# Gathering the down and the up row of a pick together, as one row of 16 KB

## The chip, the core and the metric

One NeuronCore of a Trainium2 chip runs the whole program. Times are microseconds (us) of the device for one launch. The engines are TensorE (PE in the profile), VectorE (DVE), ScalarE (ACT), GpSimd (POOL) and SyncE (SP); PEld is TensorE's loading of weights. 16 DMA engines move data between HBM and SBUF. SyncE issues the loads of weights on one queue (`hardware_dynamic`), GpSimd the gathers on another (`software_dynamic`). Everything is float32.

## The reference

Two transformer blocks follow one another on 256 tokens of width 2048. The change touches one part of the first, `peer`: per token, 8 heads choose 16 of 16,384 experts each, and every chosen expert is a down row and an up row of 2048 numbers.

```python
def peer(x, w_query, sub_keys, expert_down, expert_up):
    ...
    expert_idx = jnp.take_along_axis(cand_i.reshape(T, H, K * K), best_pos, axis=-1)
    gates = jax.nn.softmax(best_s, axis=-1).astype(x.dtype)
    def block(args):
        xb, ib, gb = args
        u = expert_down[ib]
        act = jax.nn.gelu(jnp.einsum('td,thkd->thk', xb, u), approximate=False)
        vv = expert_up[ib]
        return jnp.einsum('thk,thkd->td', gb * act, vv)
    ...
```

Before it stand attention, retention and their projections; after it a final norm and the second block (a projection, attention, a recurrent branch, an output projection, 32 routed experts, a gate).

## The kernel before

The 256 tokens lie as two tiles of 128 partitions. A token has 8 x 16 = 128 chosen experts, so a tile has 128 picks and the kernel 256 (`PICKS`). A pick n takes, for every one of the tile's 128 tokens, that token's n-th expert: two indirect DMAs of GpSimd (lines 918 and 927), each with 128 rows of 8 KB, one row for each partition. VectorE multiplies the down row by the normalized input and sums it (the dot, line 2809; the profile shows it as CUSTOM_DVE_ANT_0 and a read of the accumulator). ScalarE makes the weight from it (lines 2009 and 2011) and, for three picks in four (`BY_PE`), a diagonal matrix (line 2017), with which TensorE adds the weighted up row to four PSUM banks (line 1570, four products, eight matmuls in the trace). Every fourth pick (`BY_DVE`, n % 4 == 3) VectorE adds to H itself (line 2567); that add stands behind the next pick's dot.

The loop over `TICKS` runs on each engine in program order. Beside tick n every engine does a list of other steps (`steps_beside_picks`): during the first tile's picks mainly the second tile's projections (lines 1181, 1069 and 1002 on TensorE), in the second tile's the first tile's share of the second block (line 1415). Their weights come in units of 1 MB with rows of 8 KB into four half slots in the lower half of `W`; SyncE loads a unit (line 764) when TensorE has used the one that was there (`w_used`).

Places of the gathered rows, 8 KB a partition each: three for down rows in the upper half of `W` (`DOWN_ROWS`, taken in turn), three for up rows (the last part of `W`, the two halves of `XS`) and, from pick 12 on, a fourth: the first half of `XT` in tile 0, the second in tile 1. GpSimd goes through the picks in order: it waits until the indices are there (`idx_ready`), then until the dot three picks before is done (`dotted`), issues the down gather, waits until the up place's earlier row is added (`added` or `added_dve`; for `XT`, at first, that the queries are used) and issues the up gather. The dot waits for its down row (`down_in`), the add for its up row (`up_in`). When the last pick's rows have landed, SyncE begins with weight units of 2 MB and rows of 16 KB (`WHOLE_AGAIN`), and so does the rest of the second block, whose experts' stage also has rows of 16 KB (line 1662 and others).

GpSimd writes the descriptors of its DMAs into an area that takes 16 KB of each SBUF partition by default.

Of the kernel before, what the change touches and what calls it, by code (L numbers as in the profile page):

```python
# [5 lines left out]
P = 128  # L6
D = 2048
T2 = 2
# [15 lines left out]
PICKS = T2 * P  # L24
# [9 lines left out]
W2_F, W2_RX, W2_RG = 3072, 3080, 4104  # L34

DOWN_ROWS = 3

# [65 lines left out]

def rows_of_up():

    rows, seen = [], {}
    for n in range(PICKS):
        spare = [3] if 12 <= n < P else [4] if n >= P else []
        ring = [1, 2, 0] + spare  # L110
        b = min(ring, key=lambda b: seen.get(b, (-1, 0))[0])
        earlier, count = seen.get(b, (None, 0))
        rows.append((b, earlier, count + 1))
        seen[b] = (n, count + 1)
    return rows

UP_ROWS = rows_of_up()
GROUPS = [(0, 0, 1), (0, 1, 1)] + [(g // 4, 2 * (g % 4), 2) for g in range(1, 8)]
# [265 lines left out]
def two_blocks(nc, A, consts, gains, turned_x, turned_keys, units_of_8, units_of_4, experts, out):  # L385
# [7 lines left out]
    with ctx:  # L393
        def sb(name, shape, dt=f32):
            return ctx.enter_context(nc.sbuf_tensor(name, shape, dt))

        def sem(name):
            return ctx.enter_context(nc.semaphore(name))

        H = sb("H", [P, T2, D])
        XT = sb("XT", [P, T2, D])
        XS = sb("XS", [P, T2, D])
# [14 lines left out]
        def const(name):  # L418
# [156 lines left out]
            sem(n) for n in ("best_ready", "gate_exp", "idx_ready", "gate_ready"))  # L575
        down_in = [sem(f"down_in{b}") for b in range(DOWN_ROWS)]
        up_in = [sem(f"up_in{b}") for b in range(5)]
        gathers = sem("gathers")
# [77 lines left out]
        def moving(half, e, k):  # L656

            return half_of(half, e)[:, :, k * DE:(k + 1) * DE]

        def down_row(n):  # L660

            b = n % DOWN_ROWS
            return W[:, 2 + b // 2, (b % 2) * D:(b % 2 + 1) * D]

        def up_row(n):

            b = UP_ROWS[n][0]
            return (W[:, 3, D:2 * D], XS[:, 0, :], XS[:, 1, :], XT[:, 0, :], XT[:, 1, :])[b]

# [76 lines left out]
        def _(sp):  # L746
# [70 lines left out]
            for i in range(INDEX["in2", 0, 0, 4], WHOLE_AGAIN):  # L817
                load(i)
            sp.wait_ge(down_in[(PICKS - 1) % DOWN_ROWS], 16 * ((PICKS - 1) // DOWN_ROWS + 1))
            load(WHOLE_AGAIN)  # L820
            sp.wait_ge(up_in[UP_ROWS[PICKS - 1][0]], 16 * UP_ROWS[PICKS - 1][2])
            load(WHOLE_AGAIN + 1)
# [66 lines left out]
        def _(pool):  # L889
# [11 lines left out]

            down_t, up_t = A["peer_expert_down"][0], A["peer_expert_up"][0]
            pool.wait_ge(w_used, INDEX["query", 0, 0, 0] + 1)
            pool.wait_ge(merged, 4)
            for n in range(PICKS):
                if n == 0:
                    pool.wait_ge(idx_ready, 1)
                elif n == 2:
                    pool.wait_ge(w_used, INDEX["query", 0, 0, 1] + 1)
                elif n == 8:  # L910
                    pool.wait_ge(idx_ready, 2)
                elif n in STARTS:
                    pool.wait_ge(idx_ready, STARTS.index(n) + 2)
                row = bass.IndirectOffsetOnAxis(idx_all[:, n // P, n % P:n % P + 1], 0)
                if n >= DOWN_ROWS:
                    pool.wait_ge(dotted, n - DOWN_ROWS + 1)
                pool.sem_inc(gathers, 1)
                pool.indirect_dma_start(down_row(n), None, down_t, row).then_inc(down_in[n % DOWN_ROWS], 16)  # L918
                b, earlier, _ = UP_ROWS[n]
                if earlier in BY_DVE:  # L920
                    pool.wait_ge(added_dve, DVE_COUNT[earlier] + 1)
                elif earlier is not None:
                    pool.wait_ge(added, PE_COUNT[earlier] + 1)
                elif b >= 3:
                    pool.wait_ge(w_used, INDEX[("query", 1, 15) if b == 4 else ("query", 0, 3, 3)] + 1)
                pool.sem_inc(gathers, 1)
                pool.indirect_dma_start(up_row(n), None, up_t, row).then_inc(up_in[b], 16)  # L927

# [35 lines left out]
        def _(pe):  # L964
# [595 lines left out]
            for n in range(TICKS):  # L1560
# [3 lines left out]
                if n in BY_PE:  # L1564
                    m = PE_COUNT[n]
                    b, _, count = UP_ROWS[n]
                    pe.wait_ge(up_in[b], 16 * count)
                    pe.wait_ge(diag_ready, m + 1)
                    for c in range(4):
                        mm = pe.matmul(bank[4 * (n // P) + c][:, :], DIAG[:, m % 4, :], up_row(n)[:, c * CH:(c + 1) * CH],  # L1570
                                       start=n % P == 0, stop=n % P == P - 2)
                    mm.then_inc(added, 1)
# [589 lines left out]
        def _(dve):  # L2162
# [397 lines left out]
            def add_weighed(n):  # L2560

                b, _, count = UP_ROWS[n]
                h, j = H[:, n // P, :], n % TOPK
                dve.wait_ge(weight_ready, DVE_COUNT[n] + 1)
                dve.wait_ge(up_in[b], 16 * count)
                dve.drain()  # L2566
                STT(h, up_row(n), wts[:, j:j + 1], h, ALU.mult, ALU.add).then_inc(added_dve, 1)  # L2567

            def keep_sum(t):

                dve.wait_ge(added, PE_COUNT[P * (t + 1)])
                dve.drain()
                for c in range(4):
                    h = H[:, t, c * CH:(c + 1) * CH]
                    total = TT(h, bank[4 * t + c][:, :], h, ALU.add)
                    if t == 0:
                        total.then_inc(added_rows, 1)
                if t == 0:
                    return
                n = PICKS - 1  # L2580
                b, _, count = UP_ROWS[n]
                dve.wait_ge(weight_ready, DVE_COUNT[n] + 1)
                dve.wait_ge(up_in[b], 16 * count)
                dve.drain()
                for pair in range(2):
                    for c in (2 * pair, 2 * pair + 1):
                        h = H[:, 1, c * CH:(c + 1) * CH]
                        STT(h, up_row(n)[:, c * CH:(c + 1) * CH], wts[:, n % TOPK:n % TOPK + 1], h, ALU.mult,
                            ALU.add).then_inc(added_rows, 1)
                    for c in (2 * pair, 2 * pair + 1):  # L2590
                        keep_turn2(1, c)
                dve.drain()
                dve.sem_inc(added_dve, 1)
# [206 lines left out]
            for n in range(TICKS):  # L2800
                if n < PICKS:
                    if n in choices:
                        coming, steps = choose(choices[n][0]), choices[n][1]
                    if n == FIFTH:
                        coming, steps = choose(5), 2
                    dve.wait_ge(down_in[n % DOWN_ROWS], 16 * (n // DOWN_ROWS + 1))
                    if n >= BATCH:
# [290 lines left out]
def by_expert(inputs):  # L3098
# [9 lines left out]
INPUTS = ["x", "attn_norm", "w_in", "attn_sinks", "w_attn_branch", "w_ret_branch", "w_out", "ffn_norm",  # L3108
          "w_peer_query", "peer_sub_keys", "peer_expert_down", "peer_expert_up", "final_norm", "p_2",
          "mix_norm_2", "w_in_2", "b_forget_2", "q_norm_2", "k_norm_2", "conv_w_2", "conv_b_2",  # L3110
# [29 lines left out]
```

## Time and profile before

| | us |
|---|---|
| median of 3 runs | 3192.83 (3190.8 to 3193.37) |
| the profiled execution | 3191.38 |
| its span, first to last instruction | 3189.6 |
| first gather issued, last dot begun | 505.1, 2327.0 |
| TensorE busy | 2901.2 (91%) |
| VectorE busy | 1240.2 (39%) |
| GpSimd busy | 707.2 (22%) |

The busy shares mix several stages: the first block up to the picks (to 505 us), the picks with work beside them (to 2330), the rest of the second block, the experts (2640 to 3030) and the gate. Each is read from its own stretch. A profile's line gives what an engine waited for in brackets; a chain of waits is followed back from the last instruction.

### The profile page before, as it was taken

How to read it: one execution, taken by the hardware profiler on the slowest of the kernel's cores; microseconds unless marked ns; L12 is line 12 of the kernel's file. 1: busy time of each engine (PE TensorE's matmuls, PEld its weight loads, DVE VectorE, ACT ScalarE, POOL GpSimd, SP SyncE). 2: the span in 40 equal slices, each digit the busy share in tenths (PEclk: the TensorE clock that was granted, in tenths of full speed). 3: DMA queues.
4: the chain of work that ended last, by engine and by line, in shares of the span. 5: the costliest groups of instructions: out<-in, count | busy, mean ns of one | idle time of the engine just before them, and what ended most of it. 6: DMA issues, size and time to landing. Idle time of an engine off the chain costs nothing.

```text
span 3189.6 us, 24153 instructions
## 1 busy us (share of the span) xinstructions
PE 2901.2 (91%) x7992; PEld 1288.3 (40%) x7992; DVE 1240.2 (39%) x1939; ACT 549.3 (17%) x1310; POOL 707.2 (22%) x657
## 2 busy tenths in 40 slices
PE   8999999899989989898688787787889999999999
PEld 3444444344444334343233333333344543333344
DVE  0201004545453443444765755654542232332220
ACT  1111001112121110111223211221222121000010
POOL 0000002323224222323444433433500010110000
PEclk9999999899999999999898888998999999999999
DMA  9877888999999999999999999999987789999972
GB/s 372 315 280 288 301 347 327 412 422 421 421 421 409 422 421 421 421 421 420 410 417 415 421 422 421 421 421 422 412 341 267 259 315 426 428 429 428 428 312 79
DMA packets 140820, 1208.77 MB, mean 379 GB/s; under 512 B 15617, under 2 KB 18225, under 8 KB 20145
## 3 DMA queue, kind: packets, MB, share of 16 engines
q1 hardware_dynamic: 66656, 670.13, 52.3%
q0 software_dynamic: 74064, 537.41, 40.8%
q8 instruction: 51, 0.84, 0.1%
q14 instruction: 49, 0.39, 0.0%
HBM read 1205.38 MB, written 2.10 MB: 379 GB/s over the span
## 4 chain that ended last, share of the span: by engine, by line
PE 47%; DMA 41%; issue 4%; DVE 4%; DVEq 2%; ACT 2%; POOL 0%; SPq 0%; ACTq 0%; POOLq 0%
DMA W<-in_peer_expert_down,big 32%; PE bank L1002 14%; DMA W<-experts 7%; PE bank L1570 7%; PE bank L992 6%; PE bank L1662 5%; PE bank L1181 4%; PE bank L1732 3%; DVE W L2809 2%; PE bank L1069 2%; DVEq L2566 2%; PE bank L1644 1%; PE bank L1686 1%; DMA XT<-in_peer_expert_up,big 1%; DMA W<-units_of 1%
## 5 line engine op out<-in xcount | busy, mean ns | idle before, releaser
L2809 DVE CUSTOM_DVE_ANT_0 W<-W,big 128x2048 f32<-128x2048 f32 x256 | 586.6, 2292 | 734.7 <-DMA W<-in_peer_expert_down,big 733.5
L918 POOL DMA_INDIRECT W<-in_peer_expert_down,big x256 | 343.7, 1343 | 1223.0 <-DVE small L2809 658.7
L1570 PE MATMUL bank<-XS,big 128*128 128x512 f32 x1024 | 473.0, 608 | 53.0 <-ACT big L2017 31.0
L1570 PE MATMUL bank<-XT,big 128*128 128x512 f32 x488 | 293.2, 757 | 188.5 <-ACT big L2017 160.8
L1570 PEld LDWEIGHTS bank<-XS,big 128*128 128x128 f32 x1024 | 195.4, 194 | 311.8 <-issue 274.1
L1002 PE MATMUL bank<-W,XT 128*128 128x512 f32 x672 | 293.9, 595 | 0.0
L2009 ACT ACTIVATE small<-small 128x1 f32<-128x1 f32 x256 | 51.9, 203 | 1257.7 <-DVE small L2809 1244.2
L1570 PEld LDWEIGHTS bank<-XT,big 128*128 128x128 f32 x488 | 115.9, 247 | 354.9 <-issue 243.0
L1662 PE MATMUL bank<-W,XS 128*64 128x512 f32 x1024 | 224.9, 593 | 5.2 <-DMA W<-experts 5.2
L992 PE MATMUL bank<-W,XT 128*128 128x512 f32 x480 | 212.7, 601 | 9.6 <-DMA W<-units_of 8.3
L927 POOL DMA_INDIRECT XS<-in_peer_expert_up,big x130 | 154.0, 1185 | 247.7 <-PE bank L1570 201.9
L1181 PE MATMUL bank<-W,XT 128*128 128x512 f32 x464 | 204.0, 592 | 1.7 <-ACT big L1818 1.7
L1002 PE MATMUL bank<-W,big 128*128 128x512 f32 x448 | 194.7, 593 | 1.7 <-ACT big L1800 1.0
L1002 PEld LDWEIGHTS bank<-W,XT 128*128 128x128 f32 x672 | 127.4, 191 | 153.7 <-issue 153.5
L1069 PE MATMUL bank<-W,XT 128*128 128x512 f32 x384 | 168.3, 592 | 1.7 <-DVE XT L2175 1.7
L2567 DVE SCALAR_TENSOR_TENSOR H<-W,small,H 128x2048 f32<-128x2048 f32 x61 | 143.4, 2351 | 5.7
L1415 PE MATMUL bank<-W,XT 128*128 128x512 f32 x320 | 144.0, 592 | 0.0
L992 PEld LDWEIGHTS bank<-W,XT 128*128 128x128 f32 x480 | 91.6, 193 | 121.2 <-issue 110.6
L1069 PE MATMUL bank<-W,big 128*128 128x512 f32 x320 | 140.1, 592 | 0.0
L1662 PEld LDWEIGHTS bank<-W,XS 128*64 128x64 f32 x1024 | 77.2, 137 | 149.8 <-issue 149.8
L1644 PE MATMUL bank<-big 128*128 128x512 f32 x272 | 130.6, 611 | 0.0
L1181 PEld LDWEIGHTS bank<-W,XT 128*128 128x128 f32 x464 | 87.1, 190 | 107.3 <-issue 106.7
(405 smaller groups left out, 2384.8 us busy)
## 6 DMA issues: line engine op xcount, KB each, us to landing
W<-units_of SPq DMA_DIRECT2D x102, 2048.0 KB, 8.3
W<-experts SPq DMA_DIRECT2D x68, 2048.0 KB, 17.1
W<-units_of SPq DMA_DIRECT2D x128, 1024.0 KB, 9.6
big<-experts SPq DMA_DIRECT2D x32, 2048.0 KB, 12.4
W<-in_w_in SPq DMA_DIRECT2D x32, 1024.0 KB, 12.3
W<-in_w_ret_branch SPq DMA_DIRECT2D x16, 1024.0 KB, 12.6
W<-in_w_out SPq DMA_DIRECT2D x16, 1024.0 KB, 11.8
W<-in_w_peer_query SPq DMA_DIRECT2D x16, 1024.0 KB, 11.6
```

The source lines that it names most:

```text
L918: pool.indirect_dma_start(down_row(n), None, down_t, row).then_inc(down_in[n % DOWN_ROWS], 16)
L927: pool.indirect_dma_start(up_row(n), None, up_t, row).then_inc(up_in[b], 16)
L992: mm = pe.matmul(bank[q % 4][:, :], xt(8 * half + k, 0), slot(u)[:, k, :], start=half == 0 and k == 0, stop=half == 1 and k == 7)
L1002: mm = pe.matmul(out, lhs(k), slot(i)[:, k, :], start=first and k == 0, stop=last and k == ks - 1)
L1069: mm = pe.matmul(bank[4 + c][:, :], lhs, slot(i, D)[:, 0, c * CH:(c + 1) * CH], start=first, stop=last)
L1181: mm = pe.matmul(bank[4 + c][:, :], xt(ks * j + k, 1), slot(i, width)[:, k, c * CH:(c + 1) * CH], start=j == 0 and k == 0, stop=ks * j + k ...
L1415: mm = pe.matmul(bank[c][:, :], lhs(k), slot(i, 1024)[:, k, c * CH:(c + 1) * CH], start=first and k == 0, stop=last and k == 1)
L1570: mm = pe.matmul(bank[4 * (n // P) + c][:, :], DIAG[:, m % 4, :], up_row(n)[:, c * CH:(c + 1) * CH], start=n % P == 0, stop=n % P == P - 2)
L1644: pe.matmul(bank[t][:, :], SELT[:, buf, t * P:(t + 1) * P], YS[:, n * CH:(n + 1) * CH], start=True, stop=True).then_inc(scat_mm, 1)
L1662: mm = pe.matmul(bank[2][lo:hi, :], XTE[:, p, 8 * half + k, lo:hi], moving(half, e, k), start=half == 0 and k == 0, stop=half == 1 and k == 7)
L2567: STT(h, up_row(n), wts[:, j:j + 1], h, ALU.mult, ALU.add).then_inc(added_dve, 1)
L2809: dve.tensor_tensor_reduce(out=down_row(n), in0=down_row(n), in1=HN[n // P], scale=1.0, scalar=0.0, op0=ALU.mult, op1=ALU.add, accum_out=d ...
```

## The change

The two tables of expert rows are laid down as one, `tables`, each row of which is an expert's down row and then its up row: 16 KB. The layout is made before the launch, with the other laid arrays. A pick is then one indirect DMA of 128 rows of 16 KB, into a place for both: place 0 and place 1 are the two upper slots of `W`, place 2 is `XS`, and place 3, from pick 12 on, is a spare row that lies between the two halves of `XT` together with the half that is free in that tile.
```diff
-DOWN_ROWS = 3
...
-def rows_of_up():
+def rows_of_picks():
...
-        spare = [3] if 12 <= n < P else [4] if n >= P else []
-        ring = [1, 2, 0] + spare
+        ring = [0, 1, 2, 3] if n >= 12 else [0, 1, 2]
         b = min(ring, key=lambda b: seen.get(b, (-1, 0))[0])
...
-        XT = sb("XT", [P, T2, D])
+        xt_and_row = sb("xt_and_row", [P, 1 + T2, D])
+        XT = xt_and_row[:, 0:3:2, :]
...
+        def both_rows(n):
+
+            b = ROWS[n][0]
+            if b < 3:
+                return XSf if b == 2 else W[:, 2 + b, :]
+            return xt_and_row[:, n // P:n // P + 2, :].rearrange("p t n -> p (t n)")
+
         def down_row(n):
 
-            b = n % DOWN_ROWS
-            return W[:, 2 + b // 2, (b % 2) * D:(b % 2 + 1) * D]
+            return both_rows(n)[:, 0:D]
 
         def up_row(n):
 
-            b = UP_ROWS[n][0]
-            return (W[:, 3, D:2 * D], XS[:, 0, :], XS[:, 1, :], XT[:, 0, :], XT[:, 1, :])[b]
+            return both_rows(n)[:, D:2 * D]
...
-            sp.wait_ge(down_in[(PICKS - 1) % DOWN_ROWS], 16 * ((PICKS - 1) // DOWN_ROWS + 1))
+            sp.wait_ge(row_in[ROWS[PICKS - 1][0]], 16 * ROWS[PICKS - 1][2])
             load(WHOLE_AGAIN)
-            sp.wait_ge(up_in[UP_ROWS[PICKS - 1][0]], 16 * UP_ROWS[PICKS - 1][2])
             load(WHOLE_AGAIN + 1)
...
-                elif n == 2:
+                elif n == 1:
                     pool.wait_ge(w_used, INDEX["query", 0, 0, 1] + 1)
...
-                if n >= DOWN_ROWS:
-                    pool.wait_ge(dotted, n - DOWN_ROWS + 1)
-                pool.sem_inc(gathers, 1)
-                pool.indirect_dma_start(down_row(n), None, down_t, row).then_inc(down_in[n % DOWN_ROWS], 16)
-                b, earlier, _ = UP_ROWS[n]
+                b, earlier, _ = ROWS[n]
+                if b == 3 and earlier in range(P) and n >= P:
+                    pool.wait_ge(w_used, INDEX["query", 1, 15] + 1)
                 if earlier in BY_DVE:
                     pool.wait_ge(added_dve, DVE_COUNT[earlier] + 1)
                 elif earlier is not None:
                     pool.wait_ge(added, PE_COUNT[earlier] + 1)
-                elif b >= 3:
-                    pool.wait_ge(w_used, INDEX[("query", 1, 15) if b == 4 else ("query", 0, 3, 3)] + 1)
+                elif b == 3:
+                    pool.wait_ge(w_used, INDEX["query", 0, 3, 3] + 1)
                 pool.sem_inc(gathers, 1)
-                pool.indirect_dma_start(up_row(n), None, up_t, row).then_inc(up_in[b], 16)
+                pool.indirect_dma_start(both_rows(n), None, A["tables"], row).then_inc(row_in[b], 16)
...
-                    dve.wait_ge(down_in[n % DOWN_ROWS], 16 * (n // DOWN_ROWS + 1))
+                    dve.wait_ge(row_in[ROWS[n][0]], 16 * ROWS[n][2])
...
-    nc = bacc.Bacc("TRN2", target_bir_lowering=False, num_devices=1)
+    nc = bacc.Bacc("TRN2", target_bir_lowering=False, num_devices=1, dynamic_dma_scratch_size=8192)
...
+    laid["tables"] = np.concatenate([np.asarray(inputs[name], np.float32)[0] for name in ("peer_expert_down", "peer_expert_up")], 1)
```

On TensorE and for VectorE's adds `up_in` becomes `row_in` likewise.

## Rows read from the trace of the kernel before

**Rows 1.** The page's 40 slices: DMA busy tenths, and GB/s.

```profile
DMA  9877888999999999999999999999987789999972
GB/s 372 315 280 288 301 347 327 412 422 421 421 421 409 422 421 421 421 421 420 410 417 415 421 422 421 421 421 422 412 341 267 259 315 426 428 429 428 428 312 79
```

**Rows 2.** The page's chain that ended last, by line.

```profile
DMA W<-in_peer_expert_down,big 32%; PE bank L1002 14%; DMA W<-experts 7%; PE bank L1570 7%; PE bank L992 6%; PE bank L1662 5%; PE bank L1181 4%; PE bank L1732 3%; DVE W L2809 2%; PE bank L1069 2%; DVEq L2566 2%; PE bank L1644 1%; PE bank L1686 1%; DMA XT<-in_peer_expert_up,big 1%; DMA W<-units_of 1%
```

**Rows 3.** Windows, dot line only: window, VectorE busy (x), PEclk, DMA share, GB/s.

```profile
1320.00:1360.00 40.00, 9.20 (x8) 1.00 1.01 421
2080.00:2120.00 40.00, 13.80 (x12) 0.90 1.01 422
2280.00:2320.00 40.00, 18.38 (x16) 1.00 1.00 407
```

**Rows 4.** Windows, all engines: PE, PEld, DVE, ACT, POOL busy, PEclk, DMA, GB/s.

```profile
505.00:2330.00 1825.00, 1567.73 (x3759) 703.66 (x3758) 955.03 (x1305) 364.31 (x963) 651.40 (x512) 0.93 1.01 418
616.00:800.00 184.00, 183.13 (x468) 84.01 (x467) 95.67 (x150) 37.25 (x98) 60.35 (x42) 1.00 1.01 417
```

**Rows 5.** Waits from 500 to 2330 us: total, times, longest.

```profile
SPq L764 <- PE bank L1069: 504.3, 88, 48.7
...
DVE W L2809 <- DMA W<-in_peer_expert_down,big: 733.5, 203, 7.7
```

**Rows 6.** DMA: the software queue; issues of weights and of down rows, us to landing.

```profile
q0 software_dynamic: 74064, 537.41, 40.8%
...
W<-units_of SPq DMA_DIRECT2D x128, 1024.0 KB, 9.6
...
W<-in_peer_expert_down,big POOLq DMA_INDIRECT x256, 15.6
```

**Rows 7.** One window of the experts' stage, as rows 4.

```profile
2760.00:2820.00 60.00, 58.99 (x240) 20.56 (x236) 16.48 (x32) 5.63 (x9) 5.60 (x16) 1.00 1.01 428
```

**Rows 8.** Timeline, VectorE: dots where no weights are loaded (start, us, ... [idle]).

```profile
2261.50 2.35 DVE L2809 CUSTOM_DVE_ANT_0 W<-W,big 128x2048 f32<-128x2048 f32 x1 [2.68 <-DMA W<-in_peer_expert_down,big]
...
2271.43 2.29 DVE L2809 CUSTOM_DVE_ANT_0 W<-W,big 128x2048 f32<-128x2048 f32 x1 [2.67 <-DMA W<-in_peer_expert_down,big]
```

**Rows 9.** Timeline around four picks of the second tile, all engines.

```profile
2076.66 2.29 DVE L2809 CUSTOM_DVE_ANT_0 W<-W,big 128x2048 f32<-128x2048 f32 x1 [2.66 <-DMA W<-in_peer_expert_down,big]
...
2079.05 2.35 DVE L2567 SCALAR_TENSOR_TENSOR H<-W,small,H 128x2048 f32<-128x2048 f32 x1
...
2079.77 2.45 POOL L918 DMA_INDIRECT W<-in_peer_expert_down,big  x1 [2.77 <-DVE small L2809]
...
2080.18 6.05 PE L1570 MATMUL bank<-XT,big 128*128 128x512 f32 x8 [4.34 <-ACT big L2017]
...
2089.49 3.60 PE L1570 MATMUL bank<-XS,big 128*128 128x512 f32 x8
...
2101.50 2.29 DVE L2809 CUSTOM_DVE_ANT_0 W<-W,big 128x2048 f32<-128x2048 f32 x1 [4.54 <-DMA W<-in_peer_expert_down,big]
```

**Rows 10.** Landing times of the gathers of lines 918 (down) and 927 (up).

```profile
DMA to landing us min/median/max: 5.7/15.6/27.9
...
DMA to landing us min/median/max: 7.0/16.5/30.4
```

**Rows 11.** Timeline at the end of the picks.

```profile
2314.56 2.14 POOL L918 DMA_INDIRECT W<-in_peer_expert_down,big  x1 [0.30 <-issue]
...
2317.01 2.20 POOL L927 DMA_INDIRECT W<-in_peer_expert_up,big  x1 [0.30 <-issue]
...
2326.99 2.80 SPq L764 DMA_DIRECT2D W<-units_of  x2
...
2327.00 2.29 DVE L2809 CUSTOM_DVE_ANT_0 W<-W,big 128x2048 f32<-128x2048 f32 x1 [3.62 <-DMA W<-in_peer_expert_down,big]
...
2337.93 15.41 PE L1002 MATMUL bank<-W,XT 128*128 128x512 f32 x32
```

**Rows 12.** Timeline at the first gather.

```profile
505.09 1.03 POOL L918 DMA_INDIRECT W<-in_peer_expert_down,big  x1 [430.95 <-DVE big L2521]
```

More of the change, by code:

```diff
@@ L115, in rows_of_up @@
     return rows
-UP_ROWS = rows_of_up()
+ROWS = rows_of_picks()
 GROUPS = [(0, 0, 1), (0, 1, 1)] + [(g // 4, 2 * (g % 4), 2) for g in range(1, 8)]
@@ L575, in two_blocks @@
             sem(n) for n in ("best_ready", "gate_exp", "idx_ready", "gate_ready"))
-        down_in = [sem(f"down_in{b}") for b in range(DOWN_ROWS)]
-        up_in = [sem(f"up_in{b}") for b in range(5)]
+        row_in = [sem(f"row_in{b}") for b in range(4)]
         gathers = sem("gathers")
@@ L900, in _ @@
             pool.dma_start(WF[:, :, :], A["w_in_2"][0].rearrange("(k p) n -> p k n", p=P)[:, :, W2_F:W2_F + 8]).then_inc(late_rows, 16)
-            down_t, up_t = A["peer_expert_down"][0], A["peer_expert_up"][0]
             pool.wait_ge(w_used, INDEX["query", 0, 0, 0] + 1)
@@ L1565, in _ @@
                     m = PE_COUNT[n]
-                    b, _, count = UP_ROWS[n]
-                    pe.wait_ge(up_in[b], 16 * count)
+                    b, _, count = ROWS[n]
+                    pe.wait_ge(row_in[b], 16 * count)
                     pe.wait_ge(diag_ready, m + 1)
@@ L2560, in add_weighed @@
             def add_weighed(n):
-                b, _, count = UP_ROWS[n]
+                b, _, count = ROWS[n]
                 h, j = H[:, n // P, :], n % TOPK
                 dve.wait_ge(weight_ready, DVE_COUNT[n] + 1)
-                dve.wait_ge(up_in[b], 16 * count)
+                dve.wait_ge(row_in[b], 16 * count)
                 dve.drain()
@@ L2580, in keep_sum @@
                 n = PICKS - 1
-                b, _, count = UP_ROWS[n]
+                b, _, count = ROWS[n]
                 dve.wait_ge(weight_ready, DVE_COUNT[n] + 1)
-                dve.wait_ge(up_in[b], 16 * count)
+                dve.wait_ge(row_in[b], 16 * count)
                 dve.drain()
@@ L3108 @@
 INPUTS = ["x", "attn_norm", "w_in", "attn_sinks", "w_attn_branch", "w_ret_branch", "w_out", "ffn_norm",
-          "w_peer_query", "peer_sub_keys", "peer_expert_down", "peer_expert_up", "final_norm", "p_2",
+          "w_peer_query", "peer_sub_keys", "final_norm", "p_2",
           "mix_norm_2", "w_in_2", "b_forget_2", "q_norm_2", "k_norm_2", "conv_w_2", "conv_b_2",
```

## The prediction

> **What bounds the kernel now.** I read four views in turn. First the page's slices: from the eighth to the twenty-ninth of 40 the DMA row stands at 9 and the rate lies mostly at 420 to 422 GB/s, and then it falls [rows 1]. That is the stretch of the picks. Next the chain that ended last: its largest single entry, 32% of the span, is waiting for a down gather [rows 2]; the reader should see that the wait is for data, not for an engine. Then the stretch cut into windows with only the dot line (each dot counts twice, once for its accumulator read): whether 4 picks fall into 40 us, with half of the bytes weights, or 6, with three quarters gathers, the rate is 421 or 422 [rows 3]. So the DMA engines are full, and they are as fast on gathers as on weights of 8 KB rows. Over the whole stretch, 505 to 2330 us, it is 418 GB/s [rows 4]: 763 MB, which at 421.5 would take 1810 us and takes 1825, so some 15 us are thin places. One of them is the very end, at 407 [rows 3]. Last the waits: VectorE stands 733.5 us before down rows, and SyncE's queue waits for TensorE to free weight slots, 504.3 us on one line alone [rows 5]. Weights are early and gathers late. One part is different: from 616 to 800 us TensorE is busy 183.13 of 184 us at the full granted clock [rows 4], so there it sets the pace.
>
> **Fewer, longer rows: -20.9 us.** The change moves the same 537 MB of gathers [rows 6] in 32,768 rows of 16 KB where there were 65,536 of 8 KB. The trace of before has no 16 KB gather, but it has 16 KB rows of weights: in the experts' stage they run at 428 GB/s with a full DMA share [rows 7]. What else differs there? It has one queue instead of two. But before has a stretch with gathers alone too: dots there wait for data, and two that have one between them start 9.93 us apart, 4.97 for each [rows 8], and one pick is 2 x 128 x 8 KB = 2.097 MB, which makes 422 GB/s, the same as the mixed windows. So one queue alone does not bring 428; the row length is what is left. 536.9 MB take 1275.2 us at 421 and 1254.4 us at 428: 20.9 us less. The bounds are 0 (a gather's rows gain nothing from length) and 20.9; I take 20.9, since at 8 KB the two kinds of queue run at one rate. In the stretch where TensorE sets the pace, about 20 picks (184 us at 9 to 10 us each) can't collect their 0.08 us each: **+1.6 us**.
>
> The Trainium skill (DMA: Bandwidth & Descriptors, Why small descriptors are slow) puts the price of a packet at some 3 cycles of the engine and 32 bytes of metadata. My estimate from that page: 32,768 packets x 3.5 ns / 16 engines = 7.2 us, and 1.05 MB at its 435 GB/s = 2.4 us, together about 10 us instead of 20.9. The rows here say the larger number.
>
> **The pick's chain: what is late next.** Before, a down place came free after the dot, and an up place after the add; now one place holds both rows from issue to add, four places instead of three and four (three and three for the first 12 picks). So down rows lose their early issue, and the dot waits for the pair. Whether that costs time is decided by one turn of a place against four picks. Four picks take 24.84 us now in the mixed part of the second tile (dots at 2076.66 and 2101.50, three between) [rows 9]; with the longer rows 24.5. Where gathers run alone it is 4 x 4.97 = 19.9, and 19.6 after [rows 8]. A turn is hold, issue and landing. Hold on TensorE: dot 2.29, then ScalarE until the add starts 3.5 us after the dot's start, add 3.60 to 6.05 us [rows 9]: 7.1 to 9.6. Hold on VectorE (every fourth pick): its add stands behind the next pick's dot, so one more landing (6.2 us mixed, 4.9 alone) + 2.3 + 2.35 [rows 9] = 10.9 or 9.6. The request goes out some 0.3 us later. A 1 MB gather lands in 5.7 us at the least [rows 10]; the second half adds 2.5, so 8.2, and a weight unit in between 2.5 more. Turn: at most 10.9 + 0.3 + 10.7 = 21.9 against 24.5, and 9.6 + 0.3 + 8.2 = 18.1 against 19.6. Both fit, with 2.6 and 1.5 us to spare. In the first tile's wide part four picks take 40 us [rows 3] and nothing is near.
>
> The spare of 1.5 us is thin. If TensorE reaches the add 3 us late, the turn there is 21.1, 1.5 us over; some 40 picks lie in gather-only parts, 10 turns, so up to +15 us. On the other side the Pool now writes descriptors once per pick instead of twice; at the end of the stretch, where the rate fell to 407 over 40 us [rows 3], at most 1.4 us can come back, and with such places elsewhere I set the lower end at -3. Between -3 and +15 I take **+4 us**: nearest to the rows with a prompt TensorE.
>
> **The end of the stretch: +2.3 us.** Before, the last dot started when the last down row had landed (2327.00), while the up row was still under way; its request began 2.45 us after the down one [rows 11]. Now both land when the last byte does, and the dot, 2.29 us [rows 9], comes after it; behind it on VectorE are the sums and the turned columns, for which TensorE waits until 2337.93 [rows 11]. SyncE's first whole unit, issued at 2326.99 [rows 11], goes out later by as much. Bounds 0 and 2.5.
>
> **Edits at nothing.** The early wait for the second weight slot moves from pick 2 to pick 1: the first gather waits 430.95 us for VectorE's choice [rows 12], long after these units were used. At the second tile the wait for the last query unit stays with the first use of the fourth place, pick 128 as before. For the first 12 picks there are three places instead of three and three; the first dot needs 2.1 MB instead of 1.05, 2.5 us more, hidden by weights that fill the DMA meanwhile and by TensorE, which sets the pace from 616 us on [rows 4]; if not, 0 to 3 us. 
>
> The sum against the profiled execution (span 3189.6, time 3191.4): -20.9 + 1.6 + 4 + 2.3 = -13.0, so 3178.4; the median of the runs is 1.4 higher, 3179.8. I say 3180.
>
> **Rivals.** (a) Four places are too few: a slower kernel. Its place is the second tile, 32 turns of four. It decides from the point where a turn exceeds 24.5 us, that is when a pair lands not within 8.2 to 10.7 us but 13.4 after its issue, or when TensorE is late by 3 us on top. For it: the median landing of an 8 KB gather is 15.6 to 16.5 us [rows 10]. Against it: that is queueing behind up to six other gathers, which shrinks with the queue. At 25.8 us a turn, 1 us more than now, 32 us are lost, the first tile still gains about 10 and the end costs 2: 3192.8 + 24 = 3217. (b) The rate is not the rows' but the stage's, and gathers stay at 421: 0 - 0 + 2.3 = 3195. Against it stand the dots of the gather-only part [rows 8]. (c) Only a part of the gain comes: half of the difference in rate, were the other half the stage's own: -10.4 + 0.8 + 4 + 2.3 = -3.3, so 3189.5. The price by the page named above would lead here too. (d) Weights become the late ones. When both queues are loaded and 8 KB rows of weights alternate with 16 KB rows of gathers, a unit's own 128 rows take 7.5 us with the gather beside it instead of 5.0; landing 9.6 us now [rows 6] becomes 12 to 15, against some 15 us that three other slots give TensorE at two units in 10 us. At worst TensorE waits, gathers fill their places and the queue goes back to the weights; the bytes and the full DMA stay, and a few us go: 3183 to 3190. On the sharing itself the Trainium skill (DMA: Bandwidth & Descriptors, Queues, rings and completion order) states that an engine goes round its queues packet by packet; no row of before shows rows of two lengths side by side.
>
> **How the numbers follow.** Forecast 60%, with its own range 3170 to 3187 (thin places -3 to +15, the rest near the sum); (a) 12%; (b) 10%; (c) 10%; (d) 8%, half of it under 3186. A measurement of this kernel can tell about 0.2%, 6.4 us, from no change: faster is below 3186.4, slower above 3199.2. Faster: nearly all of the forecast and half of (d), 0.63; slower: (a) and a little of (b), 0.13; the same 0.24. The range must reach over (b) and (c), so 3169 to 3200.
>
> **What would show it.** Right: the pick stretch at 426 or 427 GB/s in its gather-heavy windows, software packets down by 32,768, dots alone 4.9 us apart, four mixed picks in 24.5 us, the stretch shorter by about 15 us and the rest after it the same. Wrong: gather-heavy windows still at 421 (b), 424 (c); a DMA share below 1 between 1600 and 2300 us with dots further apart (a); TensorE idle before weight units (d).

## The result, and the profile after

The changed kernel takes 3209.56 us (median of 4 runs, 3206.02 to 3213.67) beside 3191.82 for the kernel before (3190.63 to 3193.37): a ratio of 1.0054 [1.0043, 1.0066], 17.7 us slower, where 3180 was forecast. The four runs lie in two pairs, 3206.0 and 3206.1, 3213.0 and 3213.7. The profiled execution is of the lower pair: it took 3206.08 us, and its span is 3204.3, 14.7 more than before; what adds 7 us in the upper pair, no trace shows. Medians here are of fast executions; two of the later kernels' executions, slow at 7992 and 4289 us with a lower granted clock, are in none.

The page of the changed kernel: DMA busy tenths and GB/s of the 40 slices, the software queue (packets, MB, share), the chain by line, two issues of weights (KB each, us to landing).

```profile
DMA  9877887999999999999999999999987679999972
GB/s 375 318 280 288 304 350 307 390 422 425 422 405 406 423 424 407 425 424 423 411 420 400 423 425 427 426 422 427 392 322 275 250 316 427 429 429 428 428 314 79
...
q0 software_dynamic: 37200, 537.40, 40.1%
...
DMA xt_and_row<-tables,big 15%; PE bank L999 13%; PE bank L1567 12%; DMA W<-experts 7%; PE bank L1066 7%; PE bank L989 6%; PE bank L1178 6%; PE bank L1659 5%; PE bank L1729 3%; DMA W<-units_of 3%; DVEq L2563 3%; DMA W<-in_w_in 2%; PE bank L1641 1%; DMA W<-in_w_peer_query 1%; PE bank L1683 1%
...
W<-units_of SPq DMA_DIRECT2D x128, 1024.0 KB, 11.8
...
W<-in_w_in SPq DMA_DIRECT2D x32, 1024.0 KB, 15.0
```

Two things stand side by side here. The good slices of the picks now read mostly 423 to 427 where they read 421 or 422 [rows 1], so the longer rows are faster. But between them lie slices at 390, 405, 407, 400 and 392. In the chain the largest entry of gathers has fallen from 32% [rows 2] to 15%, TensorE's adds (line 1567; before, line 1570 with 7%) have risen to 12%, and units of weights, 1% before, stand there with 3, 2 and 1%: the end is now set in good part by when a place is given back, and a little by weights.

Windows of the changed kernel, all engines (PE, PEld, DVE, ACT, POOL busy, PEclk, DMA share, GB/s): the whole stretch, the first picks, three stretches at a lower rate, one that runs full, and the last gathers.

```profile
503.00:2341.00 1838.00, 1584.03 (x3755) 707.78 (x3754) 952.43 (x1303) 364.11 (x961) 309.82 (x256) 0.93 0.99 415
529.00:537.00 8.00, 8.00 (x15) 3.40 (x14) 2.63 (x8) 0.90 (x3) 0.94 (x1) 0.74 0.62 223
1240.00:1280.00 40.00, 40.00 (x91) 17.55 (x90) 9.26 (x7) 3.00 (x10) 5.67 (x4) 0.96 0.96 388
1720.00:1760.00 40.00, 33.09 (x95) 16.03 (x94) 21.97 (x32) 18.56 (x48) 7.16 (x6) 0.91 0.91 375
2160.00:2200.00 40.00, 30.49 (x63) 12.92 (x63) 20.85 (x17) 5.00 (x17) 5.63 (x6) 0.91 1.01 426
2280.00:2320.00 40.00, 30.51 (x96) 15.20 (x94) 26.24 (x25) 10.21 (x27) 11.21 (x8) 0.91 0.95 387
```

The same view of the kernel before, for those that do not stand in the rows already.

```profile
529.00:537.00 8.00, 8.00 (x16) 3.49 (x16) 3.43 (x8) 1.35 (x5) 1.91 (x2) 0.82 1.01 420
1240.00:1280.00 40.00, 36.75 (x86) 15.72 (x84) 13.93 (x13) 3.19 (x11) 9.23 (x9) 1.00 1.01 423
1720.00:1760.00 40.00, 35.05 (x102) 17.09 (x101) 22.74 (x24) 24.40 (x60) 21.46 (x15) 0.93 1.00 410
```

The balance follows from the first line. 1838 us at 415 GB/s are 763 MB, the bytes of before [rows 4]. With 537 MB of them at 428 and 226 MB at 421.5 they would take 1254 + 536 = 1790 us, 20 less than the 1810 of the prediction's first part; they take 48 more than that, where before 15 were lost. So if the DMA engines' gain came whole, as this sum takes it and the experiments below bear out, 33 us of idling took it back, and more: +13 for the stretch. The last dot now waits for the last byte of its pair, +2.4 (before, the up row was asked for 2.45 us after the down row [rows 11]), and the first gather went out 1.8 us sooner in this execution. From the last dot on nothing changed: 3204.3 - 2341.48 = 862.8 us against 3189.6 - 2327.00 = 862.6 [rows 11]. Together +13.8 of the span's +14.7.

Where do the DMA engines idle? In four kinds of place. **The start**, GpSimd and then TensorE, from the timeline (start, us, what, idle before and its releaser):

```profile
503.28 1.03 POOL L924 DMA_INDIRECT W<-tables,big  x1 [430.96 <-DVE big L2518]
505.49 0.98 POOL L924 DMA_INDIRECT W<-tables,big  x1 [1.18 <-PE bank L1107]
506.78 0.94 POOL L924 DMA_INDIRECT XS<-tables,big  x1 [0.31 <-issue]
534.65 0.94 POOL L924 DMA_INDIRECT W<-tables,big  x1 [26.94 <-PE bank L1567]
...
527.26 6.58 PE L1567 MATMUL bank<-W,big 128*128 128x512 f32 x8 [3.22 <-ACT big L2014]
```

Three places are filled at once, and the fourth gather waits 26.94 us for the first add. That add needs ScalarE's diagonal matrix, which comes only after other steps of TensorE and ScalarE; the add ends at 533.8. From 529 to 537 the DMA share is 0.62, with 223 GB/s instead of 420. Before, the up row waited for TensorE just as long, but the next down row had gone out 18 us earlier, from GpSimd's timeline before:

```profile
516.14 0.94 POOL L918 DMA_INDIRECT W<-in_peer_expert_down,big  x1 [3.67 <-DVE small L2809]
534.79 1.02 POOL L927 DMA_INDIRECT XS<-in_peer_expert_up,big  x1 [17.71 <-PE bank L1570]
```

**The first tile's weights**, timeline of the changed kernel, all engines:

```profile
1222.62 2.29 DVE L2806 CUSTOM_DVE_ANT_0 xt_and_row<-xt_and_row,big 128x2048 f32<-128x2048 f32 x1 [8.74 <-DMA xt_and_row<-tables,big]
...
1231.66 3.70 PE L1066 MATMUL bank<-W,big 128*128 128x512 f32 x8 [1.52 <-DMA W<-in_w_ret_branch]
...
1239.05 5.40 PE L1066 MATMUL bank<-W,big 128*128 128x512 f32 x8 [3.69 <-DMA W<-in_w_ret_branch]
...
1244.29 3.60 PE L1567 MATMUL bank<-xt_and_row,big 128*128 128x512 f32 x8
...
1248.69 0.94 POOL L924 DMA_INDIRECT xt_and_row<-tables,big  x1 [19.58 <-PE bank L1567]
```

The dot of the pick in place 3 starts at 1222.62, its add at 1244.29, 21.7 us later. Most of that is TensorE's own products, 16 us for 32 matmuls that stand before the add in program order; 5.2 us are waits for units of weights, and in the kernel before TensorE waits for no unit in the whole stretch. GpSimd stands 19.58 us before the place. Before, a down place came free when its dot was over. The window from 1240 reads 388 GB/s against 423. **Steps of VectorE**: in the second tile the window from 1720 reads 375 against 410. There VectorE's other steps beside the picks keep it busy until 1725; three dots follow at 1725.24, 1727.45 and 1729.70, and GpSimd stands 14.67 us before their adds until 1736.15. **The last gathers**, where no weights are loaded, timeline of the changed kernel, the third place's picks:

```profile
2287.26 2.46 POOL L924 DMA_INDIRECT XS<-tables,big  x1 [6.64 <-DVE H L2564]
...
2297.09 2.29 DVE L2806 CUSTOM_DVE_ANT_0 XS<-XS,big 128x2048 f32<-128x2048 f32 x1 [1.23 <-DMA XS<-tables,big]
...
2305.61 2.35 DVE L2564 SCALAR_TENSOR_TENSOR H<-XS,small,H 128x2048 f32<-128x2048 f32 x1
...
2308.77 0.94 POOL L924 DMA_INDIRECT XS<-tables,big  x1 [6.28 <-DVE H L2564]
...
2329.42 0.94 POOL L924 DMA_INDIRECT XS<-tables,big  x1 [2.44 <-DVE H L2564]
...
2341.48 2.29 DVE L2806 CUSTOM_DVE_ANT_0 XS<-XS,big 128x2048 f32<-128x2048 f32 x1 [3.08 <-DMA XS<-tables,big]
```

One turn of this place is 21.5 us, the next 20.7, where four picks of bytes need 19.6. Of the 21.5, 9.8 go from issue to dot, 10.9 until the add is over, 0.8 until the next request.

### The profile page after: what moved, and what is told of

It is laid out like the page before. It is cut to its first block, busy times and chain, and to the rows that moved or that the text cites. A ratio compares the mean times of both kernels' runs of the same rounds, so it can differ in the third digit from the quotient of the medians.

```text
span 3204.3 us, 23641 instructions
## 1 busy us (share of the span) xinstructions
PE 2919.3 (91%) x7992; PEld 1292.5 (40%) x7992; DVE 1240.6 (39%) x1939; ACT 550.0 (17%) x1310; POOL 365.8 (11%) x401
## 3 DMA queue, kind: packets, MB, share of 16 engines
q0 software_dynamic: 37200, 537.40, 40.1%
## 4 chain that ended last, share of the span: by engine, by line
PE 58%; DMA 31%; DVEq 3%; issue 3%; DVE 2%; ACT 2%; ACTq 0%; SPq 0%; POOL 0%; POOLq 0%
DMA xt_and_row<-tables,big 15%; PE bank L999 13%; PE bank L1567 12%; DMA W<-experts 7%; PE bank L1066 7%; PE bank L989 6%; PE bank L1178 6%; PE bank L1659 5%; PE bank L1729 3%; DMA W<-units_of 3%; DVEq L2563 3%; DMA W<-in_w_in 2%; PE bank L1641 1%; DMA W<-in_w_peer_query 1%; PE bank L1683 1%
## 5 line engine op out<-in xcount | busy, mean ns | idle before, releaser
L1567 PE MATMUL bank<-W,big 128*128 128x512 f32 x1024 | 469.2, 604 | 28.6 <-ACT big L2014 28.5
L1567 PE MATMUL bank<-xt_and_row,big 128*128 128x512 f32 x488 | 301.1, 775 | 182.5 <-ACT big L2014 182.5
L2806 DVE CUSTOM_DVE_ANT_0 W<-W,big 128x2048 f32<-128x2048 f32 x130 | 297.7, 2291 | 306.4 <-DMA W<-tables,big 305.4
L1567 PEld LDWEIGHTS bank<-W,big 128*128 128x128 f32 x1024 | 194.8, 193 | 283.9 <-issue 283.8
L999 PE MATMUL bank<-W,xt_and_row 128*128 128x512 f32 x672 | 294.4, 595 | 0.1
L924 POOL DMA_INDIRECT W<-tables,big x130 | 155.1, 1193 | 1174.0 <-PE bank L1567 690.2
L2806 DVE CUSTOM_DVE_ANT_0 xt_and_row<-xt_and_row,big 128x2048 f32<-128x2048 f32 x61 | 139.8, 2292 | 229.7 <-DMA xt_and_row<-tables,big 229.5
L989 PE MATMUL bank<-W,xt_and_row 128*128 128x512 f32 x480 | 211.9, 599 | 8.6 <-DMA W<-units_of 7.6
L1178 PE MATMUL bank<-W,xt_and_row 128*128 128x512 f32 x464 | 207.3, 598 | 7.7 <-DMA W<-units_of 5.9
L2806 DVE CUSTOM_DVE_ANT_0 XS<-XS,big 128x2048 f32<-128x2048 f32 x65 | 149.0, 2292 | 166.8 <-DMA XS<-tables,big 166.5
L999 PE MATMUL bank<-W,big 128*128 128x512 f32 x448 | 194.7, 593 | 1.7 <-ACT big L1797 1.0
L999 PEld LDWEIGHTS bank<-W,xt_and_row 128*128 128x128 f32 x672 | 127.3, 191 | 154.5 <-issue 153.4
L1066 PE MATMUL bank<-W,xt_and_row 128*128 128x512 f32 x384 | 174.3, 605 | 13.5 <-DMA W<-in_w_in 7.1
L1066 PE MATMUL bank<-W,big 128*128 128x512 f32 x320 | 144.6, 605 | 9.5 <-DMA W<-in_w_ret_branch 5.2
L2564 DVE SCALAR_TENSOR_TENSOR H<-XS,small,H 128x2048 f32<-128x2048 f32 x61 | 143.4, 2351 | 7.2 <-ACT small L2008 1.6
L1412 PE MATMUL bank<-W,xt_and_row 128*128 128x512 f32 x320 | 144.0, 592 | 0.0
L989 PEld LDWEIGHTS bank<-W,xt_and_row 128*128 128x128 f32 x480 | 91.3, 192 | 119.7 <-issue 109.0
L1178 PEld LDWEIGHTS bank<-W,xt_and_row 128*128 128x128 f32 x464 | 87.2, 191 | 116.6 <-issue 104.9
## 6 DMA issues: line engine op xcount, KB each, us to landing
W<-units_of SPq DMA_DIRECT2D x128, 1024.0 KB, 11.8
```

The costliest lines, as they stand in the source:

```text
L924: pool.indirect_dma_start(both_rows(n), None, A["tables"], row).then_inc(row_in[b], 16)
L989: mm = pe.matmul(bank[q % 4][:, :], xt(8 * half + k, 0), slot(u)[:, k, :], start=half == 0 and k == 0, stop=half == 1 and k == 7)
L999: mm = pe.matmul(out, lhs(k), slot(i)[:, k, :], start=first and k == 0, stop=last and k == ks - 1)
L1066: mm = pe.matmul(bank[4 + c][:, :], lhs, slot(i, D)[:, 0, c * CH:(c + 1) * CH], start=first, stop=last)
L1178: mm = pe.matmul(bank[4 + c][:, :], xt(ks * j + k, 1), slot(i, width)[:, k, c * CH:(c + 1) * CH], start=j == 0 and k == 0, stop=ks * j + k ...
L1412: mm = pe.matmul(bank[c][:, :], lhs(k), slot(i, 1024)[:, k, c * CH:(c + 1) * CH], start=first and k == 0, stop=last and k == 1)
```

## Experiments

In all of them the descriptor area stays halved, and the tables are 8 KB rows wherever a pick is two gathers.

### One part alone: the joint place without the long rows

```diff
-                pool.indirect_dma_start(both_rows(n), None, A["tables"], row).then_inc(row_in[b], 16)
+                pool.indirect_dma_start(down_row(n), None, A["peer_expert_down"][0], row).then_inc(row_in[b], 16)
+                pool.sem_inc(gathers, 1)
+                pool.indirect_dma_start(up_row(n), None, A["peer_expert_up"][0], row).then_inc(row_in[b], 16)
...
-                    dve.wait_ge(row_in[ROWS[n][0]], 16 * ROWS[n][2])
+                    dve.wait_ge(row_in[ROWS[n][0]], 32 * ROWS[n][2])
```

> The changed kernel with its four double places and its waits as they are, but each pick is two gathers of 8 KB rows again, issued back to back when the place is free; the dot waits for both. Theory A (the DMA runs dry because a place is held until its add; the longer rows do gain their 21 us): the thin places stay at some 50 us, the row gain goes, 3225 to 3235 us. Theory B (16 KB rows take the DMA from the weights, TensorE waits for weights and the loss comes from there): with 8 KB rows on both queues weights are early again, TensorE does not wait for them, 3192 to 3197 us.

Measured: 3226.63 us, ratio 1.0104 [1.009, 1.0119]. Window of this kernel, all engines:

```profile
505.00:2363.00 1858.00, 1583.57 (x3755) 711.53 (x3754) 953.53 (x1303) 364.47 (x961) 607.62 (x512) 0.92 1.00 411
```

1858 x 411 are again 763 MB, which at 421.5 take 1811: 47 us idle, as in the changed kernel (48). So the joint place is enough for that much idling even with short rows, and the long rows bring 20 us in the stretch and 0.5% in the ratios (1.0104 to 1.0054, 16 us, each ratio known to about 4 us).

That the two sums agree is in part chance, for the idling does not lie in the same places. The starts of some dots, one execution of each kernel, from VectorE's timelines, and the us by which they are later than before:

| pick | before | changed | pair of 8 KB rows |
|---|---|---|---|
| 12 | 604.21 | 610.46 (+6.3) | 618.43 (+14.2) |
| 36 | 811.63 | 819.16 (+7.5) | 833.52 (+21.9) |
| 126 | 1547.88 | 1556.74 (+8.9) | 1569.24 (+21.4) |
| 168 | 1801.38 | 1815.77 (+14.4) | 1830.05 (+28.7) |
| 234 | 2214.30 | 2222.39 (+8.1) | 2242.26 (+28.0) |
| 255 | 2327.00 | 2341.48 (+14.5) | 2363.26 (+36.3) |

Both lose at the start, from pick 126 to 168 and in the last 21 picks; between 168 and 234 neither does, and the long rows gain 6. From 36 to 126 the pair loses nothing, while the changed kernel, whose rows should gain 90 x 0.08 = 7 us there, falls back by 1: some 8 us, known to a few, that the joint place alone does not cost. In the pair the weights are on time. Two issues of units on its page, and two of its windows as above:

```profile
W<-units_of SPq DMA_DIRECT2D x128, 1024.0 KB, 9.7
W<-in_w_in SPq DMA_DIRECT2D x32, 1024.0 KB, 11.6
...
1240.00:1280.00 40.00, 40.00 (x95) 17.77 (x94) 11.57 (x10) 3.19 (x11) 7.50 (x8) 1.00 1.01 420
1720.00:1760.00 40.00, 29.80 (x75) 13.73 (x73) 27.29 (x48) 10.30 (x28) 14.78 (x13) 0.83 0.92 378
```

Units land in 9.7 and 11.6 us, not in 11.8 and 15.0, and TensorE waits for none of them from 500 to 2365 us; in the changed kernel these waits come to 27.8 us. So the late weights are the long rows' own doing, and the loss in the first tile's wide part goes with them; that they cause it is argued from there, not isolated. Why the pair loses more at the start than the changed kernel is open.

### The halves apart again, with four places for each

```diff
+                if n in SPLIT and earlier is not None and not (b == 3 and earlier < P <= n):
+                    pool.wait_ge(dotted, earlier + 1)
+                    pool.sem_inc(gathers, 1)
+                    pool.indirect_dma_start(down_row(n), None, A["peer_expert_down"][0], row).then_inc(row_in[b], 16)
...
+                if n in SPLIT:
+                    pool.indirect_dma_start(up_row(n), None, A["peer_expert_up"][0], row).then_inc(up_in[b], 16)
+                else:
+                    pool.indirect_dma_start(both_rows(n), None, A["tables"], row).then_inc(row_in[b], 16)
...
-                    pe.wait_ge(row_in[b], 16 * count)
+                    if n in SPLIT:
+                        pe.wait_ge(up_in[b], 16 * UP_COUNT[n])
+                    else:
+                        pe.wait_ge(row_in[b], 16 * count)
```

Here `SPLIT` is all 256 picks: the down half is asked for after the dot, the up half after the add, and the dot waits for its own half alone.

> The same four double places, but the two halves are freed apart: the down half is gathered again after the dot of the pick that was there, the up half after its add, 8 KB rows. So it is the kernel before with four down places and four up places. Theory A: the down rows run ahead again, by one more than before; thin places at most the 17 us of before, 3183 to 3192 us. Theory B: 8 KB rows, weights early, also about 3192; this run tells A from B only together with the back-to-back pair, which under A is 30 us slower than this one and under B the same.

Measured: 3192.95 us (11 runs), ratio 1.0001 [0.9992, 1.001]. Windows and, below, GpSimd's timeline of this kernel:

```profile
505.00:2330.00 1825.00, 1572.86 (x3757) 706.62 (x3755) 954.76 (x1304) 364.81 (x963) 628.97 (x512) 0.93 1.01 418
529.00:537.00 8.00, 8.00 (x17) 3.48 (x16) 3.43 (x8) 0.90 (x3) 2.08 (x2) 0.84 1.03 417
```

```profile
515.58 0.94 POOL L923 DMA_INDIRECT W<-in_peer_expert_down,big  x1 [3.68 <-DVE small L2830]
534.35 1.12 POOL L937 DMA_INDIRECT W<-in_peer_expert_up,big  x1 [17.83 <-PE bank L1585]
```

The up half waits for TensorE as the whole pair did (534.35 and 534.65), but the down half goes out at 515.58, and 529 to 537 runs at 417 GB/s. Same places, same rows, same area as the pair above, 33.7 us less: that is the price of a joint life. It came out level with the kernel before, where up to 9 us less were expected: a fourth down place and half the descriptor area together change nothing that can be measured. One run of both can't tell nothing from two effects that cancel.

### Three joint places throughout

```diff
-        ring = [0, 1, 2, 3] if n >= 12 else [0, 1, 2]
+        ring = [0, 1, 2]
```

> The changed kernel with three double places throughout instead of a fourth from pick 12 on. Theory A: places set the pace; a turn of about 22 us for three picks is 7.3 us a pick in the second tile against 6.1, and about 6.0 against 4.9 in the gather-only parts: some 150 us more, 3330 to 3400 us. Theory B: fewer gathers stand in the DMA's queues, so weights get more of it; at most a few us change, 3200 to 3215 us.

Measured: 3354.15 us in one run, 145 more than with four. The page's GB/s by slice of this kernel:

```profile
GB/s 374 313 274 297 318 281 402 357 426 424 422 351 423 425 425 413 426 424 337 335 375 348 366 370 374 382 379 386 328 302 286 248 287 416 428 429 429 429 341 75
```

In the first tile, where four picks take 40 us, many slices hold 422 to 426 even so; from 1509 us on, which is the first tile's last picks and the second tile (its last dot starts at 2488), they fall to between 328 and 386. So the number of places decides there, and four are just enough in the second tile's mixed part: that is rival (a)'s mechanism, met one place lower than the rival had it.

### Which picks pay: five choices of SPLIT

The kernel of the second experiment, with `SPLIT` only the first 16 picks; all but 64 to 107 and 168 to 235; all but 168 to 235; all but 64 to 107; and 0 to 15, 112 to 167 and 236 to 255:

```diff
+SPLIT = range(16)
...
+SPLIT = [n for n in range(PICKS) if not (64 <= n < 108 or 168 <= n < 236)]
...
+SPLIT = [n for n in range(PICKS) if not 168 <= n < 236]
...
+SPLIT = [n for n in range(PICKS) if not 64 <= n < 108]
...
+SPLIT = [n for n in range(PICKS) if n < 16 or 112 <= n < 168 or n >= 236]
```

> The changed kernel with only the first 16 picks as two gathers whose halves are freed apart; all others as they are. Theory A: the 5.5 us that the dots are behind by pick 12 come back and stay: 3199 to 3202 us against 3206 (or 3205 to 3208 against 3213, the other level that the changed kernel showed). Theory B: the first picks are 6% of the gathers, so at most 1 us.

> Two gathers with halves freed apart for most picks, and one gather of 16 KB rows for picks 64 to 107 (the wide part of the first tile) and 168 to 235 (the mixed part of the second), where the changed kernel's DMA was hardly ever idle. Theory A: each of these 112 picks gains 0.081 us, 9.1 us in all, less some 3 us for the thin place that the changed kernel showed at 1240 to 1280 us: 3184 to 3188 against 3193 for all picks split. Rival C (a part with single gathers loses run-ahead everywhere, so what the rows gain is given back at its ends): 3191 to 3196.

> Only picks 168 to 235 as one gather of 16 KB rows, the others as two whose halves are freed apart. Theory A: 68 x 0.081 = 5.5 us gained, 3186 to 3189. Rival C: 3191 to 3195.

> Only picks 64 to 107 as one gather of 16 KB rows. Theory A: 44 x 0.081 = 3.6 us gained, less up to 3 us where TensorE and the DMA wait for one another (1240 to 1280 us in the changed kernel): 3189 to 3193. If weights that come late are a loss of their own here (theory B, in this part alone): 3194 to 3200.

> The changed kernel with the halves freed apart where it was thin: picks 0 to 15, 112 to 167 and 236 to 255; one gather for the other 164. Theory A: 164 x 0.081 = 13.3 us gained against all picks split, less what the thin places at 880 to 1000 and 1240 to 1280 us cost (some 10 us of idle DMA): 3186 to 3193. Rival C: 3193 to 3200.

| joint picks | median us | ratio | us against before in its batch | 20.9/256 us a pick |
|---|---|---|---|---|
| none | 3192.95 | 1.0001 [0.9992, 1.001] | +0.7 | 0 |
| 168-235 | 3187.81 | 0.9984 [0.9975, 0.9993] | -5.6 | -5.6 |
| 64-107 | 3188.83 | 0.9991 [0.9982, 1.0] | -4.6 | -3.6 |
| 64-107, 168-235 | 3184.87 | 0.9978 [0.9969, 0.9987] | -8.6 | -9.1 |
| 16-111, 168-235 | 3189.47 | 0.9988 [0.9979, 0.9998] | -4.0 | -13.4 |
| 16-255 | 3201.62 | 1.0023 [1.0012, 1.0035] | +9.4 | -19.6 |
| 0-255 (the change) | 3209.56 | 1.0054 [1.0043, 1.0066] | +17.7 | -20.9 |

(Medians of 11 or 12 runs, of 4 for the last line; the last column is what the rows alone should bring.) The second to the fourth line agree with the prediction's price of the rows to about a microsecond, closer than the medians are known (some 3 us; the ratios give -5.1, -2.9 and -7.0): where four places are enough, the gain fits 0.08 us a joint pick. Four of the five medians lie in the range expected of theory A and the fifth 0.2 us below it; rival C's ranges begin 3 to 6 us above what was measured. Below the fourth line each part that joins costs more than it gains. Picks 16 to 63 and 108 to 111 should bring -4.3 and bring +4.6: 9 us lost there. Picks 112 to 167 and 236 to 255: -6.2 and +13.4, 19.6 lost, the end's 2.4 among them. The first 16: -1.3 and +8.3, 9.6 lost. That is 38 us by medians (each part to about 4), beside 33 + 2.4 by the two profiles. The choice in two parts beats both kernels: 0.9978 [0.9969, 0.9987] of the one before. Its windows, the whole stretch and one of joint picks:

```profile
505.00:2330.00 1825.00, 1573.55 (x3772) 706.25 (x3771) 961.08 (x1310) 366.12 (x964) 506.39 (x400) 0.93 1.01 420
2100.00:2140.00 40.00, 34.42 (x81) 15.66 (x82) 21.21 (x23) 10.97 (x32) 6.56 (x7) 0.91 1.01 428
```

420 where all split runs at 418, and 428 where the joint picks lie.

## Why the prediction was wrong

**Fewer, longer rows, -20.9: right as far as the runs can tell.** The pair against the changed kernel gives 16 to 20, the joint picks alone -5.6, -4.6 and -8.6 against -5.6, -3.6 and -9.1, and the windows that are full and mostly gathers read 426 to 428. Rival (b), a rate that stays at 421, is out, and so is (c), half of the gain, which had 424 there. The sum took 421 for the gathers and 421.5 for the stretch; with 421.5 in both the term is 19.3. My estimate from the Trainium skill (DMA: Bandwidth & Descriptors, Why small descriptors are slow) was 10 us for all rows; the runs here say 16 to 20.

**The pick's chain, +4 with bounds of -3 and +15: this step failed.** It was to cost 4 us, and the idling of the stretch went from 15 to 48 us, 33 more. The spare of a turn in the gather-only part was put at 1.5 us (18.1 against 19.6), and the turn measured 21.5 and 20.7. Each of its terms was too short: 9.8 us from issue to dot instead of 8.2, with a descriptor write of 2.46 us and another gather still under way; VectorE's hold 10.9 instead of 9.6, since the next dot, behind which the add stands, came 6.1 us later and not 4.9; and 0.8 instead of 0.3 to the request. I took each at its best, from rows in which nothing was late: 8.2 us is near the least that any gather of the changed kernel took to land, 7.9, and the median is 13.2. In the mixed part of the second tile, where 24.5 was the limit and 21.9 the estimate, it held: the dots of one place, VectorE's timeline after,

```profile
2142.56 2.29 DVE L2806 CUSTOM_DVE_ANT_0 W<-W,big 128x2048 f32<-128x2048 f32 x1 [1.70 <-DMA W<-tables,big]
...
2166.50 2.29 DVE L2806 CUSTOM_DVE_ANT_0 W<-W,big 128x2048 f32<-128x2048 f32 x1 [1.11 <-DMA W<-tables,big]
```

lie 23.9 us apart, at 426 GB/s, and [rows 9] showed 24.84. Around it, where tiles change and where gathers run alone, the second tile lost.

**"In the first tile's wide part ... nothing is near": failed.** The turn was compared with the time that four picks take, 40 us, and with a prompt TensorE. But TensorE's adds stand in program order behind whole steps, and the timeline at 1222 to 1249 shows 21.7 us from dot to add and then a gather that is late. Before, a late add held up only the up row, since the down row was asked for after a dot; and no unit was late, as none is in the pair of 8 KB rows, which loses nothing in this part. So here it seems to take both: long rows, behind which the units come late, and a place that waits for the add. In the stretch's waits after (500 to 2345 us: total, times, longest) it looks so:

```profile
POOL W L924 <- PE bank L1567: 690.2, 120, 26.9
...
POOL xt_and_row L924 <- PE bank L1567: 354.1, 49, 22.1
POOL XS L924 <- DVE H L2564: 333.7, 45, 9.8
DVE W L2806 <- DMA W<-tables,big: 305.4, 94, 11.5
DVE xt_and_row L2806 <- DMA xt_and_row<-tables,big: 229.5, 51, 11.7
...
DVE XS L2806 <- DMA XS<-tables,big: 166.5, 54, 5.7
```

GpSimd's three waits for an add sum to 1378 us; before, it stood mostly before dots, 658.7 us on one line. VectorE's waits for data are 701 us in sum, against 733.5 before [rows 5]: a total that hardly moved and would not by itself have shown the change.

**"Edits at nothing": the first 12 picks, 0 to 3 us, failed.** The cover named was the weights, which fill the DMA meanwhile. They did not: share 0.62 from 529 to 537. The choice of the first 16 picks alone is worth 8.3 us by medians, known to some 5. The rest of that part held nearly: GpSimd's second gather, said to wait for nothing, waits 1.18 us for TensorE, and the second experiment shows no cost of the halved area.

**The end, +2.3: in keeping with the runs.** Behind the last dot the same 862 us follow; the 2.3 by themselves no run isolates.

**TensorE's stretch, +1.6:** in keeping too. From pick 12 to 36 the dots fall back by 1.3 us against before, so no gain is collected there.

**The rivals.** (a) had the right mechanism, with 12%, and gave 3217; but it put the loss into all 32 turns of the second tile, 32 us, with a gain in the first. The second tile's mixed part held, and the loss lies in the start, in the first tile's wide part and at both ends of the second tile. That its 3217 came nearest is in part luck. (d) came in part: landing of the units went from 9.6 [rows 6] to 11.8 us, just under the 12 to 15 estimated, and of the input matrices' units to 15.0. It was priced by TensorE's own idle time, which is small (the 27.8 us), and not by the adds that stand behind TensorE's waits and hold the places. In the first tile (a) and (d) were one loop, and I priced them apart. The pair of 8 KB rows, with the same places and units on time, shows that the longer rows delay the shorter beside them, and not the later requests. This agrees with what the Trainium skill (DMA: Bandwidth & Descriptors, Queues, rings and completion order) states of an engine that goes round its queues packet by packet; the order of the packets itself no trace here shows.

## What to carry to other kernels

Two transfers that become one share the life of the longer-held half, so count not the places but what can still be asked for while the slowest engine in the loop is late; here that was worth 33.7 us, against some 20 from the longer rows. A turn of a buffer is to be compared with its limit stage by stage, with the landing and the hold that occur when an engine of it runs late, not with the shortest of each. And a merge need not be all or nothing: joining only the 112 picks whose turns have room gave 7 to 9 us.

## What the runs showed of the hardware

Where most bytes are gathers of 16 KB rows and the rest weights of 8 KB rows, the rate is 426 to 428 GB/s; with both at 8 KB it is 421 or 422. Units of 1 MB in 8 KB rows landed in 9.7 and 11.6 us (medians of two groups) beside gathers of 8 KB rows and in 11.8 and 15.0 beside gathers of 16 KB rows, from the same places. The software queue's packets fell by 36,864, not by the 32,768 rows: 512 gathers left 74,064 - 65,536 = 8,528 packets that are no rows and 256 leave 37,200 - 32,768 = 4,432, so a gather brings 16 of its own, as many as there are DMA engines. GpSimd's writing of one gather's descriptors, 0.94 us in the median, took 2.46 us at 2287.26 and up to 3.06 us elsewhere, for the same 128 rows. And the kernels scatter unlike, for a reason that no run shows: 12 runs with 16 split picks lie between 3191.63 and 3212.83, 21 us apart, and 11 runs with all split between 3191.48 and 3194.01.
